# A chunked recurrence whose triangular inverse moves from 128x128 block-diagonal products to 64x64 blocks on two quadrants

## What was changed

The inverse keeps one 64x64 block per head and chunk: chunk 0 on partitions 0 to 63, chunk 1 on 64 to 127, each multiplied on its own quadrant of TensorE's array. The heads go in two groups of three instead of three groups of two. The inverse itself (Tm) is no longer got by transposing TT: a product with the level's increment, transposed by the choice of operands, is added to it in a PSUM bank (banks 4 and 5, one a group) that keeps the sum over all levels. The other products go round in four banks instead of six. All level masks have buffers of their own, and a matrix phase has 28 steps instead of 53.

```diff
-C_IDENT, C_ONES, C_M4, C_LVL, C_SCAN, C_BD, C_IOTA, C_WM, C_EM, C_ES, C_END = (
-    0, 128, 256, 512, 1280, 1792, 1920, 2432, 2560, 2688, 2696)
+C_IDENT, C_ONES, C_M4, C_LVL, C_EYE, C_SCAN, C_BD, C_IOTA, C_WM, C_EM, C_ES, C_END = (
+    0, 128, 256, 512, 896, 1280, 1792, 1920, 2432, 2560, 2688, 2696)
...
-    Tm, TT, X1 = (A(n, T1o + 1536 + 768 * i, 6, 128) for i, n in enumerate(("inv_t", "inv_tt", "inv_x")))
-    BT = [A(f"inv_b{i}", T1o + 3840 + 768 * i, 6, 128) for i in range(2)]
+    Tm, TT, X1 = (A(n, T1o + 1536 + 384 * i, 6, 64) for i, n in enumerate(("inv_t", "inv_tt", "inv_x")))
+    BT = [None] + [A(f"inv_b{i}", T1o + 2688 + 384 * i, 6, 64) for i in range(5)]
...
-    PB = [0, 1, 2, 3, 4, 5]
+    PB = [0, 1, 2, 3]
...
-    HS = ((0, 2), (1, 3), (4,), (5,))
-    G3 = [slice(2 * k, 2 * k + 2) for k in range(3)]
+    HG = [slice(3 * g, 3 * g + 3) for g in range(2)]
+    HALF = [slice(64 * q, 64 * q + 64) for q in range(2)]
+    TB = [4, 5]
+    M4H = ((0, 1), (2,))
+    M4_ALL = [(0, 0), (0, 1), (2, 0), (2, 1)]
+    eye = cons[:, C_EYE:C_EYE + 64]
...
+    def heads(ap):
+        return ap.rearrange("p (a b) -> p a b", b=64)
+
     def pe_matrix(pe, turn, d, j):
         jt = slice(128 * j, 128 * j + 128)
         M4, ATok, At, U0 = bufs(j)
-        for i, hs in enumerate(HS):
-            b, use, before = turn.next()
-            pe.wait_ge(("prep", d), *before)
-            for n, h in enumerate(hs):
-                c, r = h // 2, slice(64 * (h % 2), 64 * (h % 2) + 64)
+
+        def quads(out, g, l, r, name=None, st=True):
+
+            for n in range(3):
+                for q in HALF:
+                    pe.mm(out[q, 64 * n:64 * n + 64], l[q, 3 * g + n, :], r[q, 3 * g + n, :], st, True,
+                          name if (n, q) == (2, HALF[1]) else None)
+        for hs in M4H:
+            banks = []
+            for e in range(2):
+                b, use, before = turn.next()
+                pe.wait_ge(("prep", d), *before)
+                banks.append(b)
+            for i, c in enumerate(hs):
                 for m, src in enumerate((T2, K)):
-                    for q in range(2):
-                        lo = 256 * n + 128 * m
-                        pe.mm(PS[b][64 * q:64 * q + 64, lo:lo + 128], src[r, c, 128 * j + 64 * q:128 * j + 64 * q + 64],
-                              AR[r, c, j, :].rearrange("p (a b) -> p a b", a=2)[:, :, 64 * q:64 * q + 64],
-                              name=("m4_ps", d, j, i) if (n, m, q) == (len(hs) - 1, 1, 1) else None)
+                    lo = 256 * i + 128 * m
+                    for e in range(2):
+                        for q in range(2):
+                            pe.mm(PS[banks[e]][HALF[q], lo:lo + 128], src[HALF[e], c, 128 * j + 64 * q:128 * j + 64 * q + 64],
+                                  AR[HALF[e], c, j, :].rearrange("p (a b) -> p a b", a=2)[:, :, 64 * q:64 * q + 64],
+                                  name=("m4_ps", d, j, hs[0], e) if (i, m, q) == (len(hs) - 1, 1, 1) else None)
             yield
...
-        for k in range(3):
+        for g in range(2):
+            pe.wait_ge(("tt", d, j, 0, g))
+            if d or j:
+                pe.wait_ge(("t", d, j - 1, 4, g) if j else ("t", d - 1, 3, 4, g))
+            else:
+                pe.wait_ge(("evict_in", 10), ("hlo", 7))
+            for n in range(3):
+                for q in HALF:
+                    pe.mm(PS[TB[g]][q, 64 * n:64 * n + 64], TT[q, 3 * g + n, :], ident[q, q], n == 0, False,
+                          ("t_ps", d, j, 0, g) if (n, q) == (2, HALF[1]) else None)
+            yield
+        for n in range(1, 6):
+            for g in range(2):
+                b, use, before = turn.next()
+                pe.wait_ge(("masked", d, j, n), ("t", d, j, n - 1, g), *before)
+                quads(PS[b], g, BT[n], Tm, ("x_ps", d, j, n, g))
+                yield
+            for g in range(2):
+                b, use, before = turn.next()
+                pe.wait_ge(("x", d, j, n, g), ("tt", d, j, n - 1, g), *before)
+                quads(PS[b], g, X1, TT, ("dt_ps", d, j, n, g))
+                if n < 5:
+                    quads(PS[TB[g]], g, TT, X1, ("t_ps", d, j, n, g), False)
+                yield
+        b, use, before = turn.next()
+        pe.wait_ge(("m4", d, j, 2, 1), ("tok", d, j, 3), *before)
+        for h in range(6):
+            for q in HALF:
+                pe.mm(PS[b][q, 64 * h:64 * h + 64], M4[q, h, 128:192], ATok[q, 3, 64 * h:64 * h + 64],
+                      name=("mv_ps", d, j) if (h, q) == (5, HALF[1]) else None)
+        yield
+        banks = []
+        for q in range(2):
             b, use, before = turn.next()
-            pe.wait_ge(("tt", d, j, 0, k), *before)
-            for a in range(2):
-                pe.tr(PS[b][:, 128 * a:128 * a + 128], TT[:, 2 * k + a, :], ident, ("t_ps", d, j, 0, k) if a else None)
-            yield
-        for n in range(1, 6):
-            for k in range(3):
-                b, use, before = turn.next()
-                pe.wait_ge(("masked", d, j, n), ("t", d, j, n - 1, k), ("tt", d, j, n - 1, k), *before)
-                for a in range(2):
-                    pe.mm(PS[b][:, 128 * a:128 * a + 128], BT[n % 2][:, 2 * k + a, :], Tm[:, 2 * k + a, :],
-                          name=("x_ps", d, j, n, k) if a else None)
-                yield
-            for k in range(3):
-                b, use, before = turn.next()
-                pe.wait_ge(("x", d, j, n, k), *before)
-                for a in range(2):
-                    pe.mm(PS[b][:, 128 * a:128 * a + 128], X1[:, 2 * k + a, :], TT[:, 2 * k + a, :],
-                          name=("dt_ps", d, j, n, k) if a else None)
-                yield
-            if n < 5:
-                for k in range(3):
-                    b, use, before = turn.next()
-                    pe.wait_ge(("tt", d, j, n, k), *before)
-                    for a in range(2):
-                        pe.tr(PS[b][:, 128 * a:128 * a + 128], TT[:, 2 * k + a, :], ident, ("t_ps", d, j, n, k) if a else None)
-                    yield
-        for q in range(2):
-            r = slice(64 * q, 64 * q + 64)
-            b, use, before = turn.next()
-            pe.wait_ge(("m4", d, j, 3), ("tok", d, j, 3), *before)
-            for h in range(6):
-                pe.mm(PS[b][r, 64 * h:64 * h + 64], M4[r, h, 128:192], ATok[r, 3, 64 * h:64 * h + 64],
-                      name=("mv_ps", d, j, q) if h == 5 else None)
+            pe.wait_ge(("tt", d, j, 5, 0), ("tt", d, j, 5, 1), ("tok", d, j, 0), *before)
+            banks.append(b)
+        for c in range(3):
+            for q in range(2):
+                for e in range(2):
+                    h = 2 * c + e
+                    pe.mm(PS[banks[q]][HALF[e], 64 * c:64 * c + 64], ATok[HALF[q], 0, 64 * h:64 * h + 64], TT[HALF[q], h, :],
+                          name=("dec_ps", d, j, q) if h == 5 else None)
         yield
         b, use, before = turn.next()
-        pe.wait_ge(("tt", d, j, 5, 2), *before)
+        pe.wait_ge(("mv", d, j), *before)
         for h in range(6):
-            pe.mm(PS[b][64 * (h % 2):64 * (h % 2) + 64, 128 * (h // 2):128 * (h // 2) + 128],
-                  ATok[:, 0, 64 * h:64 * h + 64], TT[:, h, :], name=("at_ps", d, j) if h == 5 else None)
-        yield
-        b, use, before = turn.next()
-        pe.wait_ge(("mv", d, j, 1), *before)
-        for h in range(6):
-            pe.mm(PS[b][:, 64 * h:64 * h + 64], TT[:, h, :], MV[:, 64 * h:64 * h + 64], name=("u0_ps", d, j) if h == 5 else None)
+            for q in HALF:
+                pe.mm(PS[b][q, 64 * h:64 * h + 64], TT[q, h, :], MV[q, 64 * h:64 * h + 64],
+                      name=("u0_ps", d, j) if (h, q) == (5, HALF[1]) else None)
         yield
 
...
+        def t_out(n, g):
+            ac.wait_ge(("t_ps", d, j, n, g))
+            ac.act(Tm[:, HG[g], :], heads(PS[TB[g]][:, 0:192]), ACT.Copy, name=("t", d, j, n, g))
+        for g in range(2):
+            t_out(0, g)
+            yield
+        for n in range(1, 6):
+            for g in range(2):
+                b, use, _ = turn.next()
+                ac.wait_ge(("x_ps", d, j, n, g))
+                ac.act(X1[:, HG[g], :], heads(PS[b][:, 0:192]), ACT.Copy, name=use)
+                ac.mark(("x", d, j, n, g))
+                yield
+            for g in range(2):
+                turn.next()
+                if n < 5:
+                    t_out(n, g)
+                yield
...
-    def spread(eng, out, q, n, M4, name=None):
-        k_ = q.stop - q.start
-        eng.tt(out[:, q, :].rearrange("p h (x c) -> p h x c", x=2),
-               M4[:, q, 0:64].rearrange("p h (x c) -> p h x c", x=1).to_broadcast([128, k_, 2, 64]),
-               cons[:, C_LVL + 128 * n:C_LVL + 128 * n + 128].rearrange("p (h x c) -> p h x c", h=1, x=2)
-               .to_broadcast([128, k_, 2, 64]), MUL, name=name)
+    def level(eng, out, q, n, M4, name=None):
+
```

(114 more changed lines are left out.)

## What the kernel has to compute

```python
def rwkv7_bidirectional(p_r, p_k, p_v, ...):
    for d in range(2):
        r, k, v = mix(p_r, mu_rkv[d, 0]), mix(p_k, mu_rkv[d, 1]), mix(p_v, mu_rkv[d, 2])
        ...
        y_sum = y_sum + wkv7_scan(rh, to_heads(decay, RW_HEADS), kh, vh, -kk, kk * ah, reverse=(d == 1))
        bonus_sum = bonus_sum + jnp.sum(rh * kh * r_k, axis=-1, keepdims=True) * vh
    ...
    return (y * g).astype(out_dtype)

def first_block(x, mem, ...):
    ...
        y_na = neighborhood_attention(...)
        y_rw = rwkv7_bidirectional(...)
        y_mem = memory_attention(...)
        merged = (gated sum of the three branches)
        x = x + merged @ w_out[l]
        x = x + expert_choice_ffn(rms_norm(x, norm_ffn_g[l]), ...)
```

## Baseline

| | before |
|---|---|
| median of three runs | 3681.15 us |
| profiled execution, own time | 3690.73 us |
| profiled execution, span | 3688.6 us |
| mean granted TensorE clock | 0.883 |
| TensorE (PE) busy in the span | 2916.8 us, 79% |
| VectorE (DVE) busy | 1635.8 us, 44% |
| ScalarE (ACT) busy | 1036.1 us, 28% |
| GpSimd (POOL) busy | 743.1 us, 20% |

### One profiled run, no edit

How to read it: one execution, slowest core, us unless ns; L and a number is a source line. 1 busy time by engine, 2 the same in 40 slices (tenths; PEclk the granted TensorE clock), 3 DMA queues, 4 the chain that set the end, 5 groups by cost and what they waited for, 6 DMA issues and landing times.

```text
span 3688.6 us, 38565 instructions
## 1 busy us (share of the span) xinstructions
PE 2916.8 (79%) x14534; PEld 1528.0 (41%) x14534; DVE 1635.8 (44%) x3373; ACT 1036.1 (28%) x2457; POOL 743.1 (20%) x618
## 2 busy tenths in 40 slices
PE   7689978978869999999998987887787555555555
PEld 6468757734823333333333774442333111111111
DVE  3643574354521100110011226655556767676774
ACT  2223223333200000000001314466434433433343
POOL 0412232100000000000000002332334444444442
PEclk9899988868979999999999988997888787787777
DMA  2211120032199999999997428997989999999997
GB/s 107 72 67 35 56 86 1 32 128 86 47 376 419 420 420 420 420 419 420 420 420 319 142 99 333 403 364 272 353 349 397 420 419 420 420 419 420 420 419 329
DMA packets 155978, 1068.52 MB, mean 290 GB/s; under 512 B 17296, under 2 KB 19088, under 8 KB 30352
## 3 DMA queue, kind: packets, MB, share of 16 engines
q0 software_dynamic: 75408, 543.20, 36.3%
q1 hardware_dynamic: 80384, 522.87, 35.2%
HBM read 1052.63 MB, written 13.37 MB: 289 GB/s over the span
## 4 chain that ended last, share of the span: by engine, by line
PE 54%; DMA 25%; DVE 13%; ACT 5%; issue 2%; POOL 0%; SPq 0%; DVEq 0%; ACTq 0%; POOLq 0%
PE ps L92 52%; DMA gb<-in_peer_uv,eidx 22%; PE ps L97 3%; DVE gb L146 3%; DVE inv_tt L115 1%; DMA ring<-in_wt 1%; ACT dots L168 1%; ACT L168 1%; ACT diag L168 1%; DVE wa_lo L115 1%; DMA ga<-in_eu 1%; DVE wa_hi L130 1%; DVE expert_act L115 1%; DVE rw_t L134 1%; DVE x L115 0%
## 5 line engine op out<-in xcount | busy, mean ns | idle before, releaser
L92 PE MATMUL ps<-gb,diag 64*64 64x512 f32 x4096 | 686.0, 788 | 496.1 <-ACT diag L168 496.0
L86 POOL DMA_INDIRECT gb<-in_peer_uv,eidx x512 | 559.9, 1094 | 1069.3 <-PE ps L92 816.9
L146 DVE CUSTOM_DVE_ANT_0 gb<-gb,xn 128x1024 f32<-128x1024 f32 x512 | 626.0, 1223 | 328.3 <-DMA gb<-in_peer_uv,eidx 328.1
L92 PEld LDWEIGHTS ps<-gb,diag 64*64 64x64 f32 x4096 | 145.8, 159 | 959.7 <-ACT diag L168 887.7
L92 PE MATMUL ps<-ga,xt 128*64 128x512 f32 x1120 | 330.9, 600 | 2.8 <-DVE xt L120 2.5
L115 DVE TENSOR_TENSOR expert_act<-expert_act,ps 128x512 f32<-128x512 f32 x32 | 22.0, 687 | 543.5 <-PE ps L92 543.0
L168 ACT ACTIVATE dots<-dots 128x1 f32<-128x1 f32 (+1 forms) x346 | 70.3, 203 | 663.4 <-DVE dots L146 657.5
L115 DVE TENSOR_TENSOR x<-x,ps 128x512 f32<-128x512 f32 (+1 forms) x96 | 61.4, 643 | 415.1 <-PE ps L92 414.5
L168 ACT ACTIVATE diag<-cons,dots 128x128 f32<-128x128 f32 x512 | 205.5, 401 | 40.6 <-ACT dots L168 3.0
L92 PEld LDWEIGHTS ps<-ga,xt 128*64 128x64 f32 x1120 | 118.6, 137 | 187.9 <-issue 179.9
L92 PE MATMUL ps<-h_hi,wa_hi 128*128 128x512 f32 x368 | 161.3, 438 | 40.3 <-DVE wa_lo L115 35.6
(11 more groups left out here) (313 smaller groups left out, 4108.4 us busy)
## 6 DMA issues: line engine op xcount, KB each, us to landing
ring<-in_wt SPq DMA_DIRECT2D x77, 1024.0 KB, 5.9
ga<-in_eg SPq DMA_DIRECT2D x70, 1024.0 KB, 26.3
ga<-in_eu SPq DMA_DIRECT2D x70, 1024.0 KB, 27.1
ga<-in_ed SPq DMA_DIRECT2D x68, 1024.0 KB, 27.6
gr<-in_eu SPq DMA_DIRECT2D x37, 1024.0 KB, 27.0
gr<-in_ed SPq DMA_DIRECT2D x34, 1024.0 KB, 27.8
ring<-in_eg SPq DMA_DIRECT2D x29, 1024.0 KB, 26.7
gr<-in_eg SPq DMA_DIRECT2D x29, 1024.0 KB, 27.1
```

What stands on the lines that cost most here:

```text
L86: self.e.indirect_dma_start(out, None, table, bass.IndirectOffsetOnAxis(ap=idx, axis=0)).then_inc(s, 16)
L92: i = self.e.matmul(out, l, r, start=st, stop=sp, skip_group_check=True)
L146: self.done(self.e.tensor_tensor_reduce(out=o, in0=a, in1=b, scale=scale, scalar=start, op0=o0, op1=o1, accum_out=acc), name)
```

## On the chip

The kernel now needs 1.1% less time.

The changed kernel took 3641.27 us (median of four runs, 3634.89 to 3651.92) against 3683.73 us (median of four, 3674.17 to 3691.28): the ratio is 0.9889, 95% interval 0.9855 to 0.9923, so 42 us less, with an interval of about 28 to 53 us. A second set of runs gave 0.9876 (0.9847 to 0.9904).

What follows compares the result with a forecast made beforehand. TensorE was taken to bound the recurrence: about 7 us less in each of eight pairs is 55, plus 12 from projections in idle time, minus 10 for longer bubbles, in all 57 us less, 3624 us, range 3590 to 3660.

Steps and rivals of the forecast that it cites:

- The main cause: Recurrence, about 225 to 715 us: TensorE is the bound, so its work per pair counts; about 7 us less, eight pairs, 55 us.
- The rate: Inverse's products in the recurrence: alternating between quadrants, they take 31 ns an instruction, against 114 ns for full products.
- 6 us a pair from the levels: Inverse in each pair: three sets of 24 instructions take 2.25 us a level against about 3.45, saving 6 us a pair.
- the last products: End of each pair's matrix phase, behind the inverse's levels: these products save about 1.5 us a pair.
- The 3.45 us: Inverse before the change: TensorE time set for one level, about 3.45 us, against 2.25 us with the new products.
- A projection step: Filler work on TensorE in the recurrence: three products of about 0.41 us, 1.25 us a step; 9 instead of 17 a pair.
- Projections into idle time: Recurrence: 32 steps leave the first direction, 7 go to the second preparation, 25 to the second direction; about 12 us gained.
- Longer bubbles: Recurrence: more idle time between the shorter products on TensorE takes about 10 us off the gain.
- four banks: Matrix phase of each pair: four banks in place of six give back 0.5 to 1 us a pair.
- The rival: Inverse's levels: paired products do not overlap, 55 ns, 3.9 us a level, 20 us slower in all, 3700 us; slower 0.05.

## Looking back

### Why the prediction was right, and where its terms were off

The forecast was 3624 us, 57 us less, with a range of 3590 to 3660. The kernel took 3641.27, 42 us less, inside the range.

- **The main cause, as forecast: TensorE needs less time for the inverse, and the recurrence is bound by TensorE.** In the recurrence TensorE was busy 54.4 us less (448.9 to 394.5 us) and the recurrence was 54.8 us shorter (501.9 to 447.1 us); TensorE's idle time stayed at 53 us. Two parts carry this. With the 64x64 products run on one quadrant at a time instead of alternating, the recurrence took 475.6 us and the kernel 3661.45 us. With the inverse transposed back after VectorE's sum instead of summed in PSUM by a second product, it took 487.6 us and the kernel 3669.58. With both undone it took 508.8 us, and the kernel 3695.5 us, 0.3% slower than before. So in the traces alternation is worth 21 to 29 us (508.8 to 487.6, 475.6 to 447.1) and the sum in PSUM 33 to 41 us (508.8 to 475.6, 487.6 to 447.1); in the medians of the whole kernel, against the kernel before on the same chip, 28 us of the gain of 42 were left with the first undone and 20 with the second, and with both it was 14 us slower. These amounts hold a part of the clock's, of which less was granted in all three (more on it at the end of this section). At nearly the same clock, a pair of chunks with nine projection steps took 40.4 us in the changed kernel and 47.3 with both undone (0.96), and 48.1 to 48.8 in the kernel before with nine steps a pair (0.93), so that compact blocks without either part bring little there; in the first pair of each direction, in which no chunks of a pair before run, they keep 3 to 5 us of 8 to 10.

- **The rate, sized rightly.** The prediction took 31 ns for an instruction on alternating quadrants, from older products of the same kind; the trace shows 29 (12 in 0.35 us). It expected 6 us a pair from the levels: the busy times of their groups add up to 187.9 us before and 140.3 after, 47.6 us over eight pairs, 5.95 each. It expected about 1.5 us a pair from the last products, those behind the levels: their three groups went from 30.8 to 19.2 us, 1.45 a pair. These sums count overlapping records of two groups twice, so that the close agreement shows less than it seems. The firmer check is TensorE's busy time as a whole, which counts once: 54.4 us less, 6.8 a pair, where about 7 were expected. The 3.45 us that were set for an old level do not follow from the rows named for it, 2.73 us and up to 1.22.

- **A projection step, mis-sized.** It was priced at 1.25 us, the sum of three products' lengths; from the first product to the next work it takes 0.79 to 0.89 us at full clock, since records of following products overlap. And what it adds to a pair is less again: with the old products a pair took 42.8, 48.5 and 52.7 us with 0, 9 and 17 steps, 0.6 us a step.

- **Projections into idle time, +12 us expected: wrong.** They add about the same in either direction, so that moving them changes nothing: in the kernel before, 9 steps a pair instead of 17 gave a recurrence of 503.8 us against 501.9 and, in time, a ratio of 1.0018 (0.9999 to 1.0037); in the changed kernel, 17 instead of 9 gave 443.9 against 447.1 us and 3643.68 us. This term of +12 nearly cancels with the -10 of the next point, which was not seen either: that the sum of 57 us came so near to the 54.8 of the traces is in part luck.

- **Longer bubbles, 10 us lost: not seen; four banks, 0.5 to 1 us a pair: small.** Idle time went from 53.0 to 52.6 us, and TensorE waited only 4.0 us in all eight pairs, 0.5 a pair, for VectorE to empty the banks before the operands are turned, so that this term was at its lower end and lost in the rest.

- **What the sum left out.** The second product was priced only as TensorE time in place of transposes. Its other half is a wait taken off the path: with transposes back, the next level's product came 1.49 us after VectorE began its sum. Of the 40.5 us by which the recurrence then grew, 11.7 are TensorE's idle time (52.6 to 64.3 us) and 28.8 its busy time (394.5 to 423.3 us), which holds the slower clock (0.87 against 0.91).

- **The rival, that quadrants do not overlap (55 ns an instruction, 3700 us).** At 29 ns its condition did not hold. Even with each set on one quadrant after the other, the kernel took 3661.45 us, as neighbouring sets still overlapped (48 instructions in 1.60 us, 33 ns each).

Left open: the traces show 55 us, the medians 42 and 43 us less, with intervals that reach 53 and 56. The traced execution of the kernel before was 7.0 us above the median of its runs, and that of the changed kernel 6.4 us below its own, which makes up the difference; how much of it lies in the recurrence is not known, and in the traces the time behind the recurrence varied between 2956 and 2974 us.

Nor is the clock's share fully separated. The granted clock over the recurrence was 0.90 before, 0.91 in both traces of the changed kernel, 0.88 with one quadrant at a time and 0.87 with transposes back and with both undone. In the changed kernel's trace a set of 12 instructions took 0.64 us (354.30 to 354.94 us) where the clock was at its lower level, 1.2 GHz, and 0.35 at 2.4 GHz. In the traces' clock records the lower level takes 96 us of the recurrence before, 82 in the changed kernel, 114 with one quadrant at a time, 129 with transposes back and 130 with both undone. If TensorE bounded all of that, somewhat under half of each difference would be the clock's part: up to about 6 us of the 55 us gained, and of what the undone orders cost up to about 15, 21 and 22 us (an estimate from these lengths). With both undone the recurrence would then stand some 9 us below the kernel before and not 7 above. Why the clock was lower there was not tried.

### What to carry to other kernels

Where a matrix is block-diagonal in 64x64 blocks, smaller blocks alone may bring little: here they paid because the instructions alternate between quadrants and because the value that the next level needs is summed in PSUM by another product and not transposed after an elementwise sum. Price a change on TensorE by the starts of its instructions, not by the sum of their lengths: three projection products of 1.29 us in sum were over in 0.89. When filler work moves along with a change, compare stretches with the same amount of it: here 0, 9 and 17 steps gave nearly the same gain, 5.7 to 6.9 us a pair.

### What the runs showed of the hardware that was not expected

Products on different quadrants did not start in program order. With one quadrant at a time, the records show the next set's first product on the first quadrant at 586.08 us, before the last two of the set ahead on the second quadrant, at 586.14 and 586.20 us. The Trainium skill, page "TensorE: Matmul & The Clock Gate", Part 3, on packing small matmuls, says that matmuls keep program order in start and end; these records differ, and they decide here. So the order within a set mattered less than expected: 28.5 us in the recurrence where 45 to 67 us had been expected.
